# FFN up and gate of a tile pair as a 2x2 block product in seven half-size products; down projection in eight rounds

**Trace summary.** The page is one execution under the profiler, slowest core; times in us unless marked ns, Lnnn a source line. Parts: engine busy times, 40 slices in busy tenths (PEclk is TensorE's granted clock), DMA queues, the critical chain, the costliest instruction groups (busy, mean ns, idle before and its releaser), DMA issues. The chain is left out here.

```text
span 3127.8 us, 51058 instructions
## 1 busy us (share of the span) xinstructions
PE 2930.9 (94%) x19701; PEld 2813.0 (90%) x19701; DVE 1426.1 (46%) x3237; ACT 946.5 (30%) x1697; POOL 744.7 (24%) x543
## 2 busy tenths in 40 slices
PE   7998887699998699999999999988899999999998
PEld 6998787488996599999999999968799999999998
DVE  4517773467775424432432443157724432442441
ACT  4223444455552232111211123057632211111111
POOL 1124442022112132222222123232132221222221
PEclk9999998869999799999999999989899999999999
DMA  6324442221004311111111111110111111111112
GB/s 174 87 82 131 140 146 81 42 105 52 1 1 175 125 49 41 47 47 47 40 49 49 43 49 46 36 56 1 30 42 41 47 48 47 47 43 45 54 43 74
DMA packets 270117, 195.93 MB, mean 63 GB/s; under 512 B 56388, under 2 KB 260286, under 8 KB 263407
## 3 DMA queue, kind: packets, MB, share of 16 engines
q1 hardware_dynamic: 262859, 143.19, 16.0%
q0 software_dynamic: 6912, 50.33, 4.5%
q10 hardware_dynamic: 184, 0.20, 0.0%
HBM read 176.64 MB, written 24.42 MB: 64 GB/s over the span
## 5 line engine op out<-in xcount | busy, mean ns | idle before, releaser
L590 PE MATMUL ps<-xf_hi,w_hi 128*128 128x344 f32 x2352 | 756.6, 322 | 9.9 <-POOL w_lo L581 9.9
L592 PE MATMUL ps<-xf_hi,w_lo 128*128 128x344 f32 x2352 | 753.0, 320 | 0.0
L591 PE MATMUL ps<-xf_lo,w_hi 128*128 128x344 f32 x2352 | 752.3, 320 | 0.0
L581 POOL TENSOR_TENSOR w_lo<-w_raw,w_hi 128x1024 fp32r<-128x1024 f32 (+1 forms) x162 | 384.9, 2376 | 1449.0 <-ACT w_hi L577 1449.0
L590 PEld LDWEIGHTS ps<-xf_hi,w_hi 128*128 128x128 f32 x2352 | 443.5, 189 | 11.3 <-issue 11.2
L591 PEld LDWEIGHTS ps<-xf_lo,w_hi 128*128 128x128 f32 x2352 | 443.3, 188 | 0.7 <-issue 0.7
L592 PEld LDWEIGHTS ps<-xf_hi,w_lo 128*128 128x128 f32 x2352 | 443.4, 189 | 0.0
L590 PE MATMUL ps<-hid_hi,w_hi 128*128 128x344 f32 x1056 | 339.4, 321 | 0.0
L592 PE MATMUL ps<-hid_hi,w_lo 128*128 128x344 f32 x1056 | 337.6, 320 | 0.0
L591 PE MATMUL ps<-hid_lo,w_hi 128*128 128x344 f32 x1056 | 336.9, 319 | 0.0
L577 ACT CAST w_hi<-w_raw 128x1024 fp32r<-128x1024 f32 (+1 forms) x162 | 165.6, 1022 | 389.0 <-PE ps L592 383.9
(11 more groups left out here) (571 smaller groups left out, 5327.3 us busy)
## 6 DMA issues: line engine op xcount, KB each, us to landing
w_raw<-in_ffn_w_up_dram SPq DMA_DIRECT2D x44, 512.0 KB, 3.7
w_raw<-in_ffn_w_gate_dram SPq DMA_DIRECT2D x44, 512.0 KB, 3.7
w_raw<-in_ffn_w_down_dram SPq DMA_DIRECT2D x32, 448.0 KB, 3.6
w_raw<-in_ffn_w_down_dram SPq DMA_DIRECT2D x16, 512.0 KB, 3.7
w_raw<-in_a_w_in_dram SPq DMA_DIRECT2D x14, 512.0 KB, 3.9
w_raw<-in_c_w_in_dram SPq DMA_DIRECT2D x10, 512.0 KB, 4.0
residual<-hT SPq DMA_DIRECT2D x1, 4128.0 KB, 13.1
hT<-residual SPq DMA_DIRECT2D x1, 4128.0 KB, 17.5
```

The lines of the kernel that those rows point to most:

```text
L581: pool.tensor_tensor(self.parts.lo[:, slot, 0:kt, :], self.raw[:, slot, 0:kt, :], self.parts.hi[:, slot, 0:kt, :].bitcast(F32), ALU.subtra ...
L590: pe.matmul(psum, w_hi, x_hi, start=(a == 0), stop=False)
L591: pe.matmul(psum, w_hi, x_lo, start=False, stop=False)
L592: ins = pe.matmul(psum, w_lo, x_hi, start=False, stop=(a == kt - 1))
```

**Starting point.**

| what | value |
|---|---|
| measured time, median | 3133.98 us |
| span of the profiled execution | 3127.8 us |
| TensorE busy (PE) | 2930.9 us, 94%, 19701 matmuls recorded |
| VectorE busy (DVE) | 1426.1 us, 46% |
| ScalarE busy (ACT) | 946.5 us, 30% |
| GpSimd busy (POOL) | 744.7 us, 24% |

**Computes.**

```python
def conv_ffn(xn, prev, w_up, w_gate, conv_w, conv_b, w_down):
    h = xn @ w_up
    g = xn @ w_gate
    hp = jnp.concatenate([prev.astype(h.dtype), h], axis=1)
    hc = lax.conv_general_dilated(hp, conv_w.astype(hp.dtype)[:, None, :], window_strides=(1,), padding='VALID',
                                  dimension_numbers=('NWC', 'WIO', 'NWC'), feature_group_count=D_FF) + conv_b
    return (jax.nn.gelu(hc) * g) @ w_down, hp[:, -(CONV_W - 1):]
```

**Modification.** The up and gate tile of one D_FF tile, over the two halves of D_MODEL (four k-tiles each) and the two halves of the tokens (516 columns each, in two banks of 258), are treated as one 2x2 block product by Strassen's method in fifteen sums: four sums of weight blocks, made by GpSimd for each tile (`w_sum` and in place), four of activation blocks, made once per layer by VectorE (`xp`, seven blocks with high and low part), and seven sums of results, two of them made by accumulating a product onto a bank that holds another (`ONTO`), the others by VectorE. A weight buffer is now a half tile (512 columns of data per partition), four deep. The convolution and the gelu work on token halves; the first tap moves from VectorE to ScalarE, and the sample columns' first two taps are made once for all tiles. The activation blocks take the memory that the hidden tensor had, so the down projection follows every two or three tiles, in eight rounds. The loops of the stage are written out. The program's `dynamic_dma_scratch_size` is set to 2048.

```diff
+N_OUT = 2 * KD
+SEVEN = 7
+B11, T1, T2, B21, T3, B22, N4 = range(SEVEN)
+
+BANK_OF = [0, 4, 2, 0, 2, 6, 2]
+ONTO = [False, False, False, True, False, False, True]
+
+PLAIN_BANKS = [(0, 1, 4), (5, 2, 3)]
+ROUNDS = [(0, 2), (2, 2)] + [(f, 3) for f in range(4, KF, 3)]
...
+    def load_pair(self, sp, f, up, gate):
+
+        j = self.jobs.pair(f)
+        half = KD // 2
+        self.load(sp, 0, up[:, 0:half, :], half, j + 3)
+        self.load(sp, 1, gate[:, 0:half, :], half, j + 5)
+        self.load(sp, 3 + f % 2, gate[:, half:KD, :], half, j + 7)
+        self.load(sp, 2, up[:, half:KD, :], half, j + 5)
...
+    def high(self, act, j):
+        if j >= self.jobs.n:
+            return
+        src, ready, kt = self.source(j)
+        if j >= 4:
+            act.wait_ge(self.s_prod, self.jobs.made[j - 3])
+        act.wait_ge(*ready)
+        act.copy(self.hi[:, j % 4, 0:kt, :], src).then_inc(self.s_hi, 1)
+
+    def low(self, pool, j):
+        if j >= self.jobs.n:
+            return
+        src, _, kt = self.source(j)
+        kind, f, n, _ = self.jobs.kind(j)
+        seven = kind == "seven"
+        total, a11, a21, a12 = self.total[:, :, :], self.buffer(0), self.buffer(1), self.buffer(2)
+        if seven and n == 0:
+            b = 3 + f % 2
+            pool.wait_ge(self.s_in[1], 16 * self.jobs.turn[1][f] + 16)
+            pool.wait_ge(self.s_in[b], 16 * self.jobs.turn[b][f] + 16)
+            if f:
+                pool.wait_ge(self.s_lo, self.jobs.pair(f - 1) + 6)
+            pool.tensor_tensor(total, a21, self.buffer(b), ALU.add).then_inc(self.s_sum, 1)
...
+        pool.tensor_tensor(self.lo[:, j % 4, 0:kt, :], src, self.hi[:, j % 4, 0:kt, :].bitcast(F32),
+                           ALU.subtract).then_inc(self.s_lo, 1)
+        if seven and n == 1:
+            pool.wait_ge(self.s_lo, j + 1)
+            pool.tensor_tensor(total, total, a11, ALU.subtract).then_inc(self.s_sum, 1)
+            pool.tensor_tensor(a21, a11, a21, ALU.subtract).then_inc(self.s_sum, 1)
+        if seven and n == 3:
+            pool.wait_ge(self.s_lo, j)
+            pool.tensor_tensor(total, a12, total, ALU.subtract).then_inc(self.s_sum, 1)
+
+    def product(self, pe, j, psum, x_hi, x_lo, a0, a1, start, stop, onto=False):
+        for a in range(a0, a1):
+            w_hi, w_lo = self.hi[:, j % 4, a, :], self.lo[:, j % 4, a, :]
+            first, last = start and a == a0, stop and a == a1 - 1
+            pe.matmul(psum, w_hi, x_hi(a), start=first, stop=False, skip_group_check=onto)
+            pe.matmul(psum, w_hi, x_lo(a), start=False, stop=False, skip_group_check=onto)
+            ins = pe.matmul(psum, w_lo, x_hi(a), start=False, stop=last, skip_group_check=onto)
+        return ins
...
+            def seven(j, n, a0, a1):
+
+                pe.wait_ge(ring.s_lo, j + n + 1)
+                for c in range(2):
+                    cols = slice(c * HC, (c + 1) * HC)
+                    ins = ring.product(pe, j + n, k.ps[:, BANK_OF[n] + c, 0:HC], lambda a: xp[a][:, n, 0, cols],
+                                       lambda a: xp[a][:, n, 1, cols], a0, a1, a0 == 0 and not ONTO[n],
+                                       a1 == half, ONTO[n])
+                    if a1 == half:
+                        ins.then_inc(s_prod, 1)
...
+                elif n == 3:
+                    pe.wait_ge(s_p1, f + 1)
+                elif n == 4:
+                    pe.wait_ge(s_u, f + 1)
+                elif n == 5:
+                    if f:
+                        pe.wait_ge(s_h2, f)
+                    else:
+                        pe.wait_ge(s_root, 3)
+                else:
+                    pe.wait_ge(s_g2, f + 1)
...
+                    if f == 0:
+                        pe.wait_ge(s_xl, SEVEN * 2 + SEVEN - 1)
+                        for n in range(3):
+                            bank_ready(f, n, p, True)
+                            seven(j, n, 0, half - 1)
+                        for n in range(3):
+                            pe.wait_ge(s_xl, all_x - SEVEN + n)
+                            seven(j, n, half - 1, half)
+                        for n in range(2):
+                            mean_square(0, n)
+                        pe.wait_ge(s_xl, all_x)
+                        order = range(3, SEVEN)
+                    for n in order:
+                        bank_ready(f, n, p, f == f0)
+                        seven(j, n, 0, half)
+                        if f == 0 and n == 3:
+                            mean_square(0, 2)
...
+                for x in range(2):
+                    plain(d + x, q + x, nf, hi, lo, 0, nf - 1, True, False, None, after_pair(x))
+                for x in range(2):
+                    plain(d + x, q + x, nf, hi, lo, nf - 1, nf, False, True, hid_ready, None,
...
+            for p, (f0, nf) in enumerate(ROUNDS):
+                for f in range(f0, f0 + nf):
+                    j = jobs.pair(f)
+                    if f > f0:
+                        gelu(f - 1, 1)
+                        hid_high(f - 1, f - 1 - f0, 0, p)
+                    first_copied(f)
+                    ring.high(act, j + 4)
+                    if f > f0:
+                        hid_high(f - 1, f - 1 - f0, 1, p)
+                    ring.high(act, j + 5)
+                    ring.high(act, j + 6)
+                    if f == 0:
+                        roots(0)
+                    ring.high(act, j + 7)
+                    conv_begun(f, 0)
+                    ring.high(act, j + 8)
+                    gelu(f, 0)
+                    ring.high(act, j + 9)
+                    conv_begun(f, 1)
+                    ring.high(act, j + 10)
+                gelu(f, 1)
+                hid_high(f, nf - 1, 0, p)
+                hid_high(f, nf - 1, 1, p)
+                d = jobs.downs[p]
...
+                if j == PAIRS - 1:
+                    x_low(j, B11)
+                    x_low(j, T1)
+                    third(j, temp3)
+                    second(j, temp3)
+                    x_low(j, T2)
+                    x_low(j, T3)
+                    x_low(j, B21)
+                    x_low(j, B22)
+                    fourth(j, temp3)
+                    x_low(j, N4)
+                    x_low(j - 1, N4)
...
+            def up(f, x):
+                j = jobs.pair(f)
+                z1, z2 = z[:, piece(0)], z[:, piece(1)]
+                r1, r2 = r[:, piece(0)], r[:, piece(1)]
+                hb1, hb2 = hb[:, 2:2 + HT], hb[:, 2 + HT:2 + TA]
+                dve.wait_ge(s_p1, f + 1)
+                dve.wait_ge(s_prod, made[j + 3])
+                dve.tensor_tensor(halves(su[:, :]), halves(su[:, :]), banks(2), ALU.add).then_inc(s_u, 1)
+                dve.wait_ge(s_u, f + 1)
+                dve.tensor_tensor(halves(sv[:, :]), halves(su[:, :]), banks(4), ALU.add).then_inc(s_v, 1)
+                if f == 0:
+                    reciprocal(0, 0)
+                    reciprocal(0, 1)
+                    dve.wait_ge(s_rec, 2)
+                dve.wait_ge(s_prod, made[j + 4])
+                dve.tensor_tensor(halves(hb1), banks(0), halves(r1), ALU.mult).then_inc(s_h1, 1)
+                dve.wait_ge(s_tap, 3 * f + 1)
+                dve.scalar_tensor_tensor(out=z1, in0=hb[:, 1:1 + HT], scalar=tap(f, 1), in1=z1, op0=ALU.mult,
+                                         op1=ALU.add).then_inc(s_step, 1)
+                dve.wait_ge(s_step, PAIRS + 2 * f + 1)
+                dve.scalar_tensor_tensor(out=z1, in0=hb1, scalar=tap(f, 2), in1=z1, op0=ALU.mult, op1=ALU.add).then_inc(s_conv, 1)
+                dve.wait_ge(s_v, f + 1)
+                dve.wait_ge(s_prod, made[j + 5])
+                dve.tensor_tensor(halves(sg[:, :]), halves(sv[:, :]), banks(2), ALU.add).then_inc(s_g2, 1)
+                if f == 0:
+                    reciprocal(0, 2)
+                    dve.wait_ge(s_rec, 3)
+                dve.wait_ge(s_gelu, 2 * f + 1)
+                dve.tensor_tensor(z1, z1, r1, ALU.mult).then_inc(s_zr, 1)
+                dve.wait_ge(s_prod, made[j + 6])
+                dve.tensor_tensor(halves(hb2), halves(sv[:, :]), banks(6), ALU.add).then_inc(s_h2, 1)
+                dve.wait_ge(s_h2, f + 1)
+                dve.tensor_tensor(hb2, hb2, r2, ALU.mult).then_inc(s_hb2, 1)
+                dve.wait_ge(s_hb2, f + 1)
+                dve.tensor_copy(hlast[:, f, :], hb[:, T:T + 10])
+                dve.wait_ge(s_tap, 3 * f + 3)
+                dve.scalar_tensor_tensor(out=z[:, HT:T], in0=hb[:, 1 + HT:1 + T], scalar=tap(f, 1), in1=z[:, HT:T], op0=ALU.mult,
+                                         op1=ALU.add).then_inc(s_step, 1)
+                dve.wait_ge(s_step, PAIRS + 2 * f + 2)
+                dve.scalar_tensor_tensor(out=z2, in0=hb2, scalar=tap(f, 2), in1=z2, op0=ALU.mult, op1=ALU.add).then_inc(s_conv, 1)
+                dve.wait_ge(s_prod, made[j + 7])
+                dve.tensor_tensor(halves(su[:, :]), halves(su[:, :]), banks(2), ALU.add).then_inc(s_g1, 1)
```

(240 more changed lines are left out.)

467 lines of the change are left out of this document (266 added, 201 removed).

**Forecast.** The prediction took the FFN to be bound by TensorE, with everything hanging on the matmul distance at 258 columns. It summed 3134 - 103 + 20 + 6 + 3 = 3060 us, range 3025 to 3110, faster given 0.87.

**Outcome.** Run time went down by 2.3%.

The changed kernel took 3057.85 us (median of four runs, 3055.36 to 3061.38), beside 3132.39 us for the kernel before (3125.72 to 3134.42): a ratio of 0.9765, 95% interval 0.9751 to 0.9779, about 74 us less. The two profiled executions span 3127.8 and 3059.6 us, 68.2 us apart; single executions of either kernel differ by 6 to 9 us among themselves, so the two figures agree.

A forecast was written before the change was run, and what follows sets the result against it.

The forecast's parts named there:

- The gain lies in the columns: FFN up and gate pairs: 168 matmuls at 0.1205 us against 144 at 0.157, 2.35 us a pair, 103 us in all.
- The floor: FFN matmul stream: weight loads follow at the pace of 128-column matmuls, 0.111 us each, a floor set by the loads.
- The way to a slower kernel that the prediction feared most: FFN pairs: distance on a line, 0.139 us at 258 columns, pair 23.3 us, kernel about 3195 us; slower given 0.10.
- Bubbles at the rounds: Down projection after a round's last pair: 1 to 3 us of idle PE for 16 rounds, about 20 us.
- full queues and the like: Whole kernel: small losses for full queues and the smaller DMA scratch, 3 us.
- VectorE's load over a pair: FFN pair: about 17 operations of 516 columns, 12 us, perhaps 16 us beside GpSimd, fitting under 20.2 us.
- The start of the layers: After the output projection: the last four activation blocks add some 3 us a layer, 6 us in the sum.

**Why the prediction was right, and which terms were off.**

**The gain lies in the columns.** The prediction held that a pair of up and gate tiles is bound by TensorE, and that 168 matmuls of 258 columns take less than 144 of 344, since the distance from start to start follows the columns. That was right and is the main cause of the outcome: the distance is 0.1195 us at 258 columns and 0.1573 at 344, so a pair takes 20.08 us for 22.66, and 44 pairs give 113 us. With one product done twice (24 more matmuls in each pair, nothing else) the kernel took 3177.9 us, about 122 us more, 2.9 us a pair without a gap: TensorE sets the pace and each product counts in full. The prediction had 103 us for this term, with 0.1205 for the distance; the nanosecond between is 7 us over 7392 matmuls, and the rest is mostly rounding.

**The floor was near.** The way to a slower kernel that the prediction feared most was a straight line between 0.111 us at 128 columns and 0.157 at 344, so 0.139 at 258. It fell on the first trace. With the matmuls cut from 258 to 200 columns the distance was 0.111 us again, not the 0.0955 that the columns would give. So there is a flat part and then a slope: 344 columns 0.157, 258 columns 0.1195, 200 and 128 columns 0.111. Weight loads follow one another at the same 0.111 us in the short stream, one for each matmul; that they are what holds it is an inference from this agreement. The Trainium skill's page "TensorE: Matmul & The Clock Gate" gives a weight load its columns divided by 1.2 in ns, in its section "LDWEIGHTS (loading the stationary operand)", so by estimate 107 ns for 128 columns; the 0.111 us here agree to within 4%. The Trainium skill's same page, in its section "Back-to-back issue gap", gives sustained distances of about 81 ns at 128 columns and 131 ns at 512; the 0.111 at 128 and 0.157 at 344 of these float32 streams don't agree with it, and the measurement decides.

**Bubbles at the rounds: right in kind, 24 us for 20.** The prediction said that the last hidden tile of a round comes 5 to 7 us behind its last product, and that the down projection's first matmuls cover 5.6 us of it with three tiles and 2.8 with two. TensorE and VectorE of the changed kernel at the end of a three-tile round:

```profile
1562.92 0.28 PE L732 MATMUL ps<-xp,w_hi 128*128 128x258 f32 x1
...
1564.52 1.40 DVE L1330 SCALAR_TENSOR_TENSOR conv<-hbuf,cols,conv 128x516 f32<-128x516 f32 x1
1565.84 0.68 DVE L1332 TENSOR_TENSOR sum_u<-sum_u,ps 128x516 f32<-128x516 f32 x1
...
1567.16 0.69 DVE L1337 TENSOR_TENSOR conv<-conv,rstd 128x516 f32<-128x516 f32 x1
1567.89 0.70 DVE L1340 TENSOR_TENSOR conv<-conv,sum_g 128x516 f32<-128x516 f32 x1
1568.50 1.47 DVE L1343 TENSOR_TENSOR hid_lo<-conv,hid_hi 128x516 fp32r<-128x516 f32 x2
...
1569.34 0.40 PE L732 MATMUL ps<-hid_hi,w_hi 128*128 128x344 f32 x1 [0.23 <-DVE hid_lo L1343]
```

TensorE turns from the last product of the pair to the down projection at 1563.28; VectorE is 2.5 us late for it, with the previous steps of the convolution, then needs five operations up to the low part of the first token half, and the waiting matmul starts at 1569.34, 6.1 us behind. Three tiles cover all but 0.2 us of idle time; with two, the matmuls start 2.5 us late in all. By the windows a three-tile round costs 0.8 us (34.8 for 34.0), the ten of them without the last of each layer 8 us, and a two-tile round 2.8 to 4.5 us, the four of them 16 us. Close to 5 of the 24 aren't stops but matmuls at a lower granted clock behind the stops (0.94 over three of the two-tile rounds), for which the prediction had no term. The kernel before with such rounds and plain pairs had no gap in three-tile ones (33.9 us) and took 15 us more in all, some 4 of them in the four two-tile rounds: by its code it finishes the hidden tile in three chunks as the gate product goes, while the seven products deliver both token halves only near the end.

**Not foreseen: layer 0's last round, 16 us.** The prediction had 3 us for full queues and the like. There the down projection runs beside the making of the next norm's input, and its tiles last 4.2 us of matmuls now instead of 9.9. The chain in the changed kernel, VectorE with ScalarE and GpSimd, from the third low part of one tile over the first chunk of the next:

```profile
1864.65 0.58 DVE L1399 SCALAR_TENSOR_TENSOR xf_lo<-hT,cols,xf_hi 128x344 fp32r<-128x344 f32 x1 [0.65 <-ACT xf_hi L1191]
...
1865.14 0.50 DVE L1215 TENSOR_TENSOR hT<-hT,ps 128x344 f32<-128x344 f32 x1
...
1865.89 0.56 ACT L1191 ACTIVATE xf_hi<-hT,cols 128x344 fp32r<-128x344 f32 x1
...
1866.07 2.01 POOL L859 TENSOR_TENSOR hbuf<-hbuf,square 128x1032 f32<-128x1032 f32 x1
...
1866.49 1.96 DVE L1399 SCALAR_TENSOR_TENSOR xf_lo<-hT,cols,xf_hi 128x344 fp32r<-128x344 f32 x1 [0.85 <-ACT xf_hi L1191]
1868.38 0.50 DVE L1215 TENSOR_TENSOR hT<-hT,ps 128x344 f32<-128x344 f32 x1
```

VectorE adds a chunk, waits for ScalarE's high part of it, makes the low part, and only then adds the next; and once per tile, at its first chunk, the low part takes 1.96 us beside GpSimd's addition of the squares of the tile before. A tile takes 6.53 us so, and TensorE stops four times in the round for 1.4 to 1.9 us. The round took 45.2 us for 34.0, and the input projection behind it 124.2 for 119.3. Some 3 of these 16 us are matmuls at the lower clock behind stops, twice 11 or 12 of them with 0.287 us from start to start:

```profile
1884.00:1893.40 9.40, 7.46 (x37) 6.93 (x36) 5.96 (x9) 5.27 (x9) 4.95 (x4) 0.82 0.10 28
1900.00:1906.00 6.00, 3.60 (x15) 3.63 (x16) 4.25 (x5) 2.22 (x4) 2.35 (x2) 0.76 0.16 44
```

With GpSimd's addition cut to 8 columns the distance from tile to tile was 5.15 us and the kernel took 3045.5 us; with each low part made behind the next chunk's addition, as in the kernel before, it was 5.05 us and the kernel took 3052.75. In this stretch of the trace the two took 10.7 and 10.9 us off the 16. The prediction looked at VectorE's load over a pair, and not at this stretch, where the same work met fewer than half the matmuls.

**The start of the layers: 2 us for 6.** The prediction charged 3 us a layer for the last activation blocks, which can only be made once the output projection has ended. TensorE does wait up to 3.7 us for them, and the first two pairs of layer 0 take 51.1 us for 40.2; but the first part of the kernel before lost nearly as much, 190.4 us for 181.3 in its eight pairs. In layer 1 it is 49.9 us for 40.2 beside 190.6 for 181.3.

**The sum.** 113 gained, less 24 for the rounds, 16 for layer 0's end, 2 for the start, 2 for layer 1's end and 1 of unrelated scatter, are 68, beside 68.2 between the spans. The prediction's 103 - 20 - 6 - 3 = 74 came to nearly the same place since a gain 10 us too small and losses 16 us too small partly cancel: the mechanism and the main term were right, and the closeness of the total is partly luck. The seven products bring 113 us and the structure around them costs some 44; with an eighth product in that structure, as the plain scheme would need, the kernel was 49 us slower than before.

**What to carry to other kernels.**

Cut a matmul stream's columns only down to where the distance still follows them, and read that from shorter matmuls in the same trace: here an eighth fewer columns in all, in pieces of 258 instead of 344, made a pair 11% shorter, while a further cut to 200 took only 0.008 us off a matmul. When a change makes one phase's unit of work smaller, go through every stretch in which another engine's fixed work ran beside that unit (here the norm's chain beside a down tile of 9.9, now 4.2 us) and not only through the phase that is changed. A chain that crosses engines for each chunk wants the next chunk's first step ahead of this chunk's last.

**What the runs showed of the hardware.**

**A bubble can cost more than its length.** In a two-tile round TensorE stood for 0.6 and, 1.2 us of matmuls later, for another 1.6 us; 1.6 us after it went on, the distance at 344 columns rose from 0.157 to 0.287 us, which is 344 / 1.2, for some 3.5 us. TensorE of the changed kernel, and the window:

```profile
1225.63 0.40 PE L732 MATMUL ps<-hid_hi,w_hi 128*128 128x344 f32 x1 [1.56 <-DVE hid_lo L1343]
...
1227.40 0.49 PE L732 MATMUL ps<-hid_hi,w_hi 128*128 128x344 f32 x1
1227.68 0.49 PE L733 MATMUL ps<-hid_lo,w_hi 128*128 128x344 f32 x1
1227.97 0.49 PE L734 MATMUL ps<-hid_hi,w_lo 128*128 128x344 f32 x1
...
1225.60:1230.50 4.90, 4.87 (x20) 4.64 (x21) 3.50 (x7) 0.69 (x2) 0.73 (x1) 0.68 0.08 19
...
1287.50:1313.00 25.50, 23.36 (x146) 22.57 (x145) 17.38 (x31) 5.84 (x12) 10.51 (x11) 1.00 0.17 49
```

The granted clock is 0.68 over those 4.9 us, a part of them at the lower of its two levels, 1.2 GHz. Of the four two-tile rounds the three with such a spell took 26.9 to 27.1 us (granted clock 0.94), and the one without, the last row, 25.5 us. The spell costs 1.6 us, two thirds as much again as the 2.5 us by which the stops set the matmuls back. It isn't bound to the place: in the run with GpSimd's addition cut, the first two-tile round of layer 0 took 25.5 us and the second 27.1, the other way round than here. Where the stops were the same and no spell came, the runs don't tell why.

**VectorE beside GpSimd.** A low part of 344 columns that reads two operands from SBUF took 0.58 us alone and 1.96 us when it started 0.4 us after the start of a 2.01 us addition of GpSimd, ending 0.4 us behind it; VectorE's addition with one operand from PSUM took 0.50 us also at 1865.14, beside a 1.02 us operation of GpSimd that had started at 1865.09. The Trainium skill's page "SBUF — State Buffer", section "Who interferes with whom", says that a VectorE instruction with two SBUF inputs contends with a GpSimd one that reads SBUF, and calls the ports that they share an exclusive lock; this trace agrees, 1.96 us for 0.58. Shortening GpSimd's addition to 8 columns brought the 0.58 us back.
